# Two lower levels of a block-triangular inverse computed in folded 64-row tiles, in an RWKV-7 recurrence of a hybrid decoder layer

**Trace summary.** How to read it: one execution, slowest core, us unless ns; L and a number is a source line. 1 busy time by engine, 2 the same in 40 slices (tenths; PEclk the granted TensorE clock), 3 DMA queues, 4 the chain that set the end, 5 groups by cost and what they waited for, 6 DMA issues and landing times. The chain is left out here.

```text
span 1510.1 us, 29226 instructions; the slowest of 8 cores (1500.7 to 1510.1 us)
## 1 busy us (share of the span) xinstructions
PE 1374.7 (91%) x11499; PEld 1009.2 (67%) x11499; DVE 982.9 (65%) x1783; ACT 739.5 (49%) x1397; POOL 450.4 (30%) x596
## 2 busy tenths in 40 slices
PE   5887989999999999999995379999999997999987
PEld 5883454846475465746483168898888994888853
DVE  3686555545552555555523588989869867999872
ACT  2332323433233333433214748888768654777741
POOL 1103304112221403121103321232313221898931
PEclk9999999999999999999997559999969998999999
DMA  8961131121413131121113122322111143856101
GB/s 277 303 216 56 63 85 63 42 93 43 105 43 113 63 88 60 51 94 46 57 54 90 30 58 53 82 53 75 46 29 43 21 101 91 198 132 175 58 2 56
DMA packets 106325, 128.73 MB, mean 85 GB/s; under 512 B 49574, under 2 KB 84489, under 8 KB 101545
## 3 DMA queue, kind: packets, MB, share of 16 engines
q1 hardware_dynamic: 105965, 126.79, 29.4%
q0 software_dynamic: 224, 0.08, 0.2%
HBM read 90.83 MB, written 36.00 MB: 84 GB/s over the span
## 5 line engine op out<-in xcount | busy, mean ns | idle before, releaser
L511 PE MATMUL pmm<-hh,wh 128*128 128x512 f16 (+2 forms) x824 | 262.2, 332 | 17.2 <-ACT hh L588 8.3
L511 PE MATMUL pmm<-hl,wh 128*128 128x512 f16 (+2 forms) x824 | 262.3, 332 | 0.0
L511 PE MATMUL pmm<-hh,wl 128*128 128x512 f16 (+2 forms) x824 | 262.2, 332 | 0.0
L700 DVE RECIPROCAL stdb<-stdb 128x512 f32<-128x512 f32 (+1 forms) x48 | 122.5, 2553 | 141.5 <-ACT stdb L638 141.5
L798 POOL CAST stage<-qn 128x512 f16<-128x512 f32 (+1 forms) x48 | 24.1, 503 | 490.1 <-DVE qn L706 490.1
L2245 ACT ACTIVATE p<-psc,kfac,sc 128x512 f32<-128x512 f32 x160 | 124.2, 777 | 49.8 <-PE psc L2335 49.0
L511 PEld LDWEIGHTS pmm<-hh,wh 128*128 128x128 f16 x824 | 81.0, 98 | 91.0 <-ACT hh L588 14.2
L2220 POOL TENSOR_TENSOR plo<-p 128x512 f16<-128x512 f32 x116 | 133.6, 1179 | 17.8 <-ACT p L2245 17.6
L511 PEld LDWEIGHTS pmm<-hl,wh 128*128 128x128 f16 x824 | 80.9, 98 | 73.6 <-issue 11.6
L511 PEld LDWEIGHTS pmm<-hh,wl 128*128 128x128 f16 x824 | 81.0, 98 | 68.1 <-issue 1.9
L2431 DVE TENSOR_REDUCE kfac<-pm 128x1 f32<-128x512 f32 x160 | 104.8, 684 | 16.6 <-PE pm L2294 15.6
(11 more groups left out here) (387 smaller groups left out, 3499.4 us busy)
## 6 DMA issues: line engine op xcount, KB each, us to landing
xt<-in_x SPq DMA_DIRECT2D x32, 512.0 KB, 9.6
wst<-in_w_in SPq DMA_DIRECT2D x8, 1860.0 KB, 16.9
adaw<-in_ada_w SPq DMA_DIRECT2D x8, 1536.0 KB, 15.6
scratch_z<-stage SPq DMA_DIRECT2D x40, 256.0 KB, 2.0
scratch_v<-vst SPq DMA_DIRECT2D x8, 1040.0 KB, 6.3
v<-scratch_v SPq DMA_DIRECT2D x8, 1040.0 KB
scratch_k<-stage SPq DMA_DIRECT2D x32, 256.0 KB, 2.5
zf<-scratch_z SPq DMA_DIRECT2D x16, 256.0 KB, 3.0
```

The costliest lines, as they stand in the source:

```text
L511: mm = nc.tensor.matmul(out, lhs(l, k), rhs(r, k), start=(k == 0 and c == 0), stop=(k == KT - 1 and c == 2))
L700: nc.vector.reciprocal(stdb[:, t], stdb[:, t]).then_inc(qk_rec, 1)
```

**Timings so far.**

| quantity | value |
|---|---|
| time, median of 3 runs | 1513.77 us (1511.82 to 1516.64) |
| profiled execution, its own time | 1511.85 us |
| span of the profiled execution, slowest core | 1510.1 us (cores 1500.7 to 1510.1) |
| TensorE busy | 1374.7 us, 91% of the span |
| VectorE busy | 982.9 us, 65% |
| ScalarE busy | 739.5 us, 49% |
| GpSimd busy | 450.4 us, 30% |
| mean granted TensorE clock, all cores | 0.955 to 0.959 |

**Task.**

```python
SEQ, RWKV_HEADS, HEAD_DIM = 4096, 4, 64

def rwkv7_time_mix(z, mu, w0, w2, a0, a2, k_k, k_a, r_k, ln_g, ln_b):
    ...
    log_w = -DECAY_SCALE * jax.nn.sigmoid(w0 + jnp.tanh(wd) @ w2)
    a = jax.nn.sigmoid(a0 + ad @ a2)
    kk = (k * k_k).reshape(B, S, RWKV_HEADS, HEAD_DIM)
    kk = kk / jnp.maximum(jnp.linalg.norm(kk, axis=-1, keepdims=True), 1e-12)
    k = k * (1.0 + (a - 1.0) * k_a)
    ...
    def step(state, inp):
        r_t, w_t, k_t, v_t, kk_t, a_t = inp
        sa = jnp.einsum('bhij,bhj->bhi', state, -kk_t)
        state = (state * w_t[:, :, None, :]
                 + sa[..., :, None] * (kk_t * a_t)[:, :, None, :]
                 + v_t[..., :, None] * k_t[:, :, None, :])
        return state, jnp.einsum('bhij,bhj->bhi', state, r_t)
    ...

def reference(x, c, ...):
    for l in range(DEPTH):                      # DEPTH = 1
        mod = jax.nn.silu(c) @ ada_w[l] + ada_b[l]
        shift, scale, gate = jnp.split(mod[:, None, :], 3, axis=-1)
        h = rms_norm(x, norm_pre[l]) * (1.0 + scale) + shift
        u = h @ w_in[l]
        q, k, v, f_logit, z_rwkv, p_pool, g = jnp.split(u, IN_IDX, axis=-1)
        y_fox = fox_attention(q, k, v, f_logit, fox_q_gain[l], fox_k_gain[l], fox_f_bias[l])
        y_rwkv = rwkv7_time_mix(z_rwkv, ...)
        y_pool = multiscale_pool(p_pool, pool_w[l], pool_scale[l])
        y = jnp.concatenate([y_fox, y_rwkv, y_pool], axis=-1) * jax.nn.silu(g)
        x = x + gate * rms_norm(y @ w_out[l], norm_post[l])
    return x
```

**Modification.**

`X` held a full 128x128 matrix for each head. Now it holds the two diagonal 64x64 blocks folded on top of one another: rows 0 to 63 with columns 0 to 63, and rows 64 to 127 with columns 64 to 127, in 64 columns (`folded`). At levels 0 and 1 each product of 128x128 weights with 64 columns becomes two products of 64x64 weights with 32 columns, one on each diagonal quarter of TensorE's array (`tile_rows`), so 8 matmul instructions of the source instead of 4 for each call. `T`'s copies, the masked copies into `X` and the transposes cover half the columns; the first transpose goes to a tile of its own, `XF`, and since `XT` is no longer written in full, GpSimd zeroes it once (`clears`). Two orders change as well: TensorE's `k_scores(n + 1, 0)` moves from between the two `joined` calls of level 0 to behind `right_side(n, 1)`, and ScalarE's `gates(n + 4)` moves behind `t_out(n + 1, 0, 1)`.

```diff
--- before.py
+++ after.py
@@ -907,7 +907,8 @@
     bkt = sb("bkt", [P, 2, CB, 4, P])
     vt = sb("vt", [P, 2, CB, 2 * P])
     bon = sb("bon", [P, H])
-    X = sb("X", [P, 2, CB, H, C])
+    X = sb("X", [P, 2, CB, H, HC])
+    XF = sb("XF", [P, CB, H, HC])
     T = sb("T", [P, CB, H, HC])
     dA = sb("dA", [DN * Q, DB * DB + P])
     dX = sb("dX", [DN * Q, DB * DB + P])
@@ -928,7 +929,7 @@
     onesf = sb("onesr", [P, C])
     floor = sb("floor", [P, 1])
     mA = sb("mA", [P, 2, 2, C], I32)
-    mN = sb("mN", [P, 2, HC], I32)
+    mN = sb("mN", [P, 2, HC // 2], I32)
     lng, lnb = m.lng, m.lnb
     pwb = sb("pwb", [P, 2, P])
     front = [ps(f"front{c}", (P, 2, 512)) for c in range(CB)]
@@ -959,7 +960,7 @@
     psc, mf = early[:, 1792:1792 + 2 * P], late[:, 7 * P:8 * P]
 
     cst, par, par_late, cstep, dset = sem("cst"), sem("par"), sem("par_late"), sem("cstep"), sem("dset")
-    factor_set, zeros, pw_set, akr_zero = sem("factor_set"), sem("zeros"), sem("pw_set"), sem("akr_zero")
+    factor_set, zeros, pw_set, clears = sem("factor_set"), sem("zeros"), sem("pw_set"), sem("clears")
     z_in, v_in = ([sem(f"{n}{s}") for s in range(2)] for n in ("z_in", "v_in"))
     r_in, p_in = sem("r_in"), sem("p_in")
 
@@ -1028,6 +1029,18 @@
     def flat(t):
         return t.rearrange("p h t -> p (h t)")
 
+    def folded(r):
+        return slice(r.start % HC, r.start % HC + r.stop - r.start)
+
+    def left_half(t, l):
+        return t.rearrange("p h (b two x) -> p h b two x", two=2, x=DB << l)[:, :, :, 0, :]
+
+    def tile_rows(j):
+        return slice(j * HC, (j + 1) * HC)
+
+    def below_of(c, l):
+        return T[:, c, :, :] if l == NL - 1 else flat(T[:, c, :, :])[:, 0:H * HC // 2].rearrange("p (h t) -> p h t", h=H)
+
     def rows(h):
 
         return slice((h % 2) * HD, (h % 2) * HD + HD)
@@ -1091,7 +1104,7 @@
             past(sp, x_out, b, 16)
             for j in range(DN):
                 r = slice(j * DB, (j + 1) * DB)
-                sp.dma_start(X[r, b % 2, :, :, r].rearrange("p c h j -> p (c h) j"), m.DX[j].rearrange("g i j -> i g j"))\
+                sp.dma_start(X[r, b % 2, :, :, folded(r)].rearrange("p c h j -> p (c h) j"), m.DX[j].rearrange("g i j -> i g j"))\
                     .then_inc(x_in.sem, 16)
 
         load_z(0)
@@ -1242,7 +1255,9 @@
             chain(nc.gpsimd.memset(f[:, :, 0:nn], 1.0))
             keep(f, -nn, [[-2 * nn, nb], [0, 2 * nn]], 1)
             keep(f, 2 * nn - 1, [[2 * nn, nb], [0, 2 * nn]], -1)
-            chain(nc.gpsimd.tensor_copy(mN[:, l, :].rearrange("p (b x) -> p b x", x=nn), f[:, :, 0:nn]))
+            for j in range(2):
+                r = tile_rows(j)
+                chain(nc.gpsimd.tensor_copy(mN[r, l, :].rearrange("p (b x) -> p b x", x=nn), f[r, j * nb // 2:(j + 1) * nb // 2, 0:nn]))
         pool.sem_inc(cst, 1)
         nc.gpsimd.memset(rowf, TOP).then_inc(row_step, 1)
         for row, f in ((1, 32.0), (2, 1.0 / 32)):
@@ -1265,8 +1280,9 @@
                 decay_between(n + 4)
                 r_k(n + 4)
             if n == -3:
-                nc.gpsimd.memset(akr[:], 0.0).then_inc(akr_zero, 1)
-                nc.gpsimd.memset(rkr[:], 0.0).then_inc(akr_zero, 1)
+                nc.gpsimd.memset(XT[:], 0.0).then_inc(clears, 1)
+                nc.gpsimd.memset(akr[:], 0.0).then_inc(clears, 1)
+                nc.gpsimd.memset(rkr[:], 0.0).then_inc(clears, 1)
             if own(n - 2):
                 scaled(n - 2)
             if n == BLOCKS - 3:
@@ -1377,8 +1393,9 @@
         def t_out(b, l, c):
 
             r = slice(HC, C) if l == NL - 1 else slice(0, P)
+            w = HC if l == NL - 1 else HC // 2
             past(act, t_mm, b, at(l, c))
-            activate(flat(T[r, c, :, :]), bank[4 + c][r, 0:H * HC], ACT.Copy).then_inc(t_d.sem, 1)
+            activate(flat(T[r, c, :, :])[:, 0:H * w], bank[4 + c][r, 0:H * w], ACT.Copy).then_inc(t_d.sem, 1)
 
         def last_corner(b, c):
 
@@ -1455,10 +1472,10 @@
                 deviation_log(n - 2)
             if there(n + 1):
                 t_out(n + 1, 0, 0)
+            if there(n + 1):
+                t_out(n + 1, 0, 1)
             if there(n + 4):
                 gates(n + 4)
-            if there(n + 1):
-                t_out(n + 1, 0, 1)
             if normed(n - 1):
                 negative_mean(n - 1)
                 centred_square(n - 1, 0)
@@ -1607,11 +1624,13 @@
             past(pe, x_d, b, at(l, c))
             for h in range(H):
                 if l < NL - 1:
-                    left = X[:, b % 2, c, h, :].rearrange("p (b two x) -> p b two x", two=2, x=DB << l)[:, :, 0, :]
-                    g = mm(bank[4 + c][:, h * HC:(h + 1) * HC], abr[:, b % 3, c, h, :], left, start=True, stop=True)
+                    left = left_half(X[:, b % 2, c, :, :], l)
+                    for j in range(2):
+                        r = tile_rows(j)
+                        g = mm(bank[4 + c][r, h * HC // 2:(h + 1) * HC // 2], abr[r, b % 3, c, h, r], left[r, h, :, :], start=True, stop=True)
                 else:
                     g = mm(bank[4 + c][HC:C, h * HC:(h + 1) * HC], abr[0:HC, b % 3, c, h, HC:C],
-                           X[0:HC, b % 2, c, h, 0:HC], start=True, stop=True)
+                           X[0:HC, b % 2, c, h, :], start=True, stop=True)
             g.then_inc(t_mm.sem, 1)
 
         def joined(b, l, c):
@@ -1620,7 +1639,9 @@
             D = bank[4 + c][:, H * HC:2 * H * HC]
             for h in range(H):
                 if l < NL - 1:
-                    g = mm(D[:, h * HC:(h + 1) * HC], XT[:, b % 2, c, h, :], T[:, c, h, :], start=True, stop=True)
+                    for j in range(2):
+                        r = tile_rows(j)
+                        g = mm(D[r, h * HC // 2:(h + 1) * HC // 2], XF[r, c, h, :] if l == 0 else XT[r, b % 2, c, h, r], below_of(c, l)[r, h, :], start=True, stop=True)
                 else:
                     g = mm(D[0:HC, h * HC:(h + 1) * HC], T[HC:C, c, h, :], XT[HC:C, b % 2, c, h, HC:C], start=True, stop=True)
             g.then_inc(d_mm.sem, 1)
@@ -1639,6 +1660,8 @@
 
         def solve(n, c):
 
+            if n == 0 and c == 0:
+                pe.wait_ge(clears, 3)
             past(pe, x_d, n, at(NL, CB - 1))
             past(pe, r_d, n, c + 1)
             for h in range(H):
@@ -1712,10 +1735,11 @@
             if there(n + 1):
                 below(n + 1, 0, 1)
                 joined(n + 1, 0, 0)
-                k_scores(n + 1, 0)
                 joined(n + 1, 0, 1)
             if there(n):
                 right_side(n, 1)
+            if there(n + 1):
+                k_scores(n + 1, 0)
             if n == BLOCKS - 1:
                 look(pe, 2)
             if there(n + 1):
@@ -1829,25 +1853,27 @@
             past(dve, x_in, b, 16 * DN)
             past(dve, u_mm, b - 2, CB)
             for c in range(CB):
-                nc.vector.transpose(XT[:, b % 2, c, :, :], X[:, b % 2, c, :, :]).then_inc(x_d.sem, 1)
+                nc.vector.transpose(XF[:, c, :, :], X[:, b % 2, c, :, :]).then_inc(x_d.sem, 1)
 
         def halves(l):
 
-            return mN[:, l, :].rearrange("p (b x) -> p b x", x=DB << l).unsqueeze(1).to_broadcast([P, H, P // (2 * DB << l), DB << l])
+            return mN[:, l, :].rearrange("p (b x) -> p b x", x=DB << l).unsqueeze(1).to_broadcast([P, H, HC // (2 * DB << l), DB << l])
 
         def widened(b, l, c):
 
             past(dve, d_mm, b, at(l, c))
-            D = bank[4 + c][:, H * HC:2 * H * HC]
-            left = X[:, b % 2, c, :, :].rearrange("p h (b two x) -> p h b two x", two=2, x=DB << l)[:, :, :, 0, :]
+            D = bank[4 + c][:, H * HC:H * HC + H * HC // 2]
+            left = left_half(X[:, b % 2, c, :, :], l)
             done(low_d, b, at(l, c), copy_if(left, halves(l), D.rearrange("p (h b x) -> p h b x", h=H, x=DB << l)))
             if l == 0:
-                g = nc.vector.transpose(XT[:, b % 2, c, :, :], X[:, b % 2, c, :, :])
+                for j in range(2):
+                    r = tile_rows(j)
+                    g = nc.vector.transpose(XT[r, b % 2, c, :, r], X[r, b % 2, c, :, :])
             else:
                 for j in range(2):
                     lo = slice(j * HC, j * HC + 32)
                     hi = slice(j * HC + 32, j * HC + 64)
-                    g = nc.vector.transpose(XT[lo, b % 2, c, :, hi], X[hi, b % 2, c, :, lo])
+                    g = nc.vector.transpose(XT[lo, b % 2, c, :, hi], X[hi, b % 2, c, :, 0:32])
             g.then_inc(x_d.sem, 1)
 
         def state_passed(n, c):
@@ -1963,7 +1989,7 @@
             if there(n + 4):
                 operands(n + 4)
             if n == -2:
-                dve.wait_ge(akr_zero, 2)
+                dve.wait_ge(clears, 3)
                 dve.wait_ge(par_late, 16 * nlate)
                 chain(tt(pwb[:], pwb[:], psc[:].rearrange("p (k j) -> p k j", k=2), ALU.mult))
                 for g, wn in enumerate(WINDOWS):
```

**After the run.** Run time went up by 6.0%.

The changed kernel is slower: 1606.8 us median of 4 executions (1597.53 to 1661.63) against 1515.2 us for the kernel before on the same chip, a ratio of 1.0597 with a 95% interval of 1.0512 to 1.0682. The profiled execution took 1598.49 us. (Single executions of any kernel are disturbed, with all cores of a die slower; the ratios leave those out, medians and ranges don't.)

The account below looks back on a forecast made before the run. The prediction took TensorE to bound the recurrence, with VectorE and ScalarE right behind. Savings of 9 us in the last four steps and 8 us in some 11 full steps summed to 17 us, giving 1497 us, 1478 to 1528 in 8 of 10 cases.

Parts of the forecast that it names:

- TensorE sets the pace, VectorE and ScalarE stand right behind it: Full recurrence step: TensorE busy 22.94 of 23.0 us, VectorE with 21.27 us of work, ScalarE with 19.23 us.
- A folded group takes 0.6 us instead of 0.95: TensorE, levels 0 and 1: 16 folded matmuls at 0.04 us each, saving 0.35 us in each of 8 groups, 2.8 us a step.
- The work saved is worth 17 us, of it 0.7 us in a full step: Recurrence: 0.7 us kept in some 11 full steps, 8 us; 2.3 us in each of the last four, 9 us.
- The gates behind the second T let ScalarE hand over the level 1 copies late: Full steps: gates wait for the second T, ScalarE idles a microsecond or more, level 1 copies come later; 0.7 us kept.
- The clock is the strongest way to a slower kernel, with three more falls of 12 us, 36 us, and a chance of slower of 0.22: Recurrence: TensorE waiting for ScalarE could fall to 0.50 clock three more times, 12 us each, 1533 us; slower: 0.22.

**Why the prediction was wrong.**

The main cause is TensorE's granted clock. It is at half in a part of every step of the recurrence: over 15 steps it is 0.72 on the mean, against 0.97 before. Those steps take 431.64 us instead of 344.65. The price of the half clock, estimated as time times missing share of the clock, is 121 us against 10 before; where the same work was traced at both levels this estimate was a sixth to a third too high (39.4 us for 34.1 measured, 5.2 for 3.9), so some 80 to 95 us more go to the clock. That price is why a change that takes work from TensorE made the kernel 6.0% slower. The proof is the changed kernel with 12 useless 128x128 products put into the longest wait of each step: it does more and was 62 us faster than the changed kernel, 1536.04 against 1598.49 us, at clocks of 0.946 to 0.959 instead of 0.888 to 0.896, while in the step that was traced in both the product behind the wait started no earlier: 3.99 us behind the start of the group ahead of it in either.

Step by step:

- *TensorE sets the pace, VectorE and ScalarE stand right behind it.* Right. It is also what turned against the change: with about 20 us of work on VectorE and 19 us on ScalarE in a step, time taken from TensorE comes out partly as idle time.
- *A folded group takes 0.6 us instead of 0.95.* Right in direction, too careful: it takes 0.49 us. The saving was added up as 0.35 us for each of 8 groups, 2.8 us a step; measured are 8 * (0.95 - 0.49) = 3.7 us of TensorE's work.
- *The work saved is worth 17 us, of it 0.7 us in a full step.* Nearly right for steps at full clock. With the gates put back, the first three steps, all at full clock, took 20.49, 21.38 and 21.75 us instead of 21.90, 22.41 and 22.85, so 1.0 to 1.4 us a step. In the changed kernel itself, with its waits, 23 us are left by the estimate for the clock, and 9 us or fewer when that is scaled to the measured pairs.
- *The gates behind the second T let ScalarE hand over the level 1 copies late.* Right, and much under-sized: "a microsecond or more" of idle ScalarE became up to 3.2 us of idle TensorE, 26.8 us in 12 waits instead of 1.4 us in 2. The two orders alone, without folded tiles, made the kernel 5.4% slower; of the 15 steps' 427.64 us, 81 us go to the clock by the estimate, and at least 12 us more than before to the waits as such. I had the late copies in hand and counted them only among the reasons to keep 0.7 of the 2.8 us. I should have laid ScalarE's list of work behind the gates beside TensorE's: gates, factor of k and norm of block n+4 and more lie between the second T and the level 1 copies, 1043.28 - 1035.84 = 7.4 us in one traced step, and TensorE had about 4 us of work for that time.
- *The clock is the strongest way to a slower kernel, with three more falls of 12 us, 36 us, and a chance of slower of 0.22.* This is the step that failed. That a wait for ScalarE's copies is followed by half clock was right: before, a wait of 1.17 us was followed by some 25 us of it. But I took the fall for a rare event. The wait comes back in 12 of the 15 steps, and all 15 had a mean clock of 0.82 or less. In the step traced closely the fall was smaller than I had it: some 10 us of half clock, and 3.9 us of time against the same step with the useless products. In the number of steps the term was far too small, in the cost of one rather too large. And a part of the loss needs no late copies: in the last three of the 15 steps there are no gates and TensorE doesn't wait for T, yet they took 83.54 us at a clock of 0.57 instead of 59.21 us at 1.00. There the clock fell at a wait of 1.74 us for VectorE. With the two orders changed and no folded tiles the same three steps took 59.78 us at 1.00, so this part, 24 of the 87 us, comes with the folded tiles. The prediction had no term for it.

So folding alone is enough to lose. With the gates alone put back to their old place the kernel was 3.2% slower than before, and with both orders as before, the folded tiles alone, also 3.2%, by the two of its six executions that can be compared. Issued twice, so that TensorE had fewer gaps, the folded products kept the clock at 0.947 to 0.957, and two executions took 1530.25 and 1533.53 us, some 1.3% above the kernel before. So narrow products as such don't bring it down; that TensorE is left with too little to do would explain this run. It doesn't explain another: with two wide products put in front of each folded group TensorE was busy for 398.79 of 400.85 us, and the clock still fell, on some cores for three steps on end and on others not. What beside gaps decides the clock stays open, and so does how the 3.2% divide.

The Trainium skill tells of a kernel that cycles through the banks of PSUM, in TensorE: Matmul & The Clock Gate, section "A second HAM failure mode: psum-queue depth-cycling": its TensorE pauses briefly but often between groups of matmuls, so it swings between its two clock levels, and pays for each swing. The trace agrees for the first 12 steps of the changed kernel, one of which goes 1.00, 0.50, 1.00 within 27.61 us, behind a wait of 2.87 us; the run with wide products added, whose clock fell in a step with TensorE busy for 26.58 of 26.58 us, shows that pauses aren't the only way there.

**What to carry to other kernels.**

Where TensorE is the busiest engine by a small margin, less work for it isn't a gain until the next engine is relieved as well: look at what it will wait for, in each iteration, and at what its granted clock did behind the waits that the trace already has. A wait that recurs in a loop is to be priced in every iteration, with the fall of the clock that one such wait showed as a rough bound for each. And an engine's order of work is to be moved only with a list of what then stands between the moved piece and the next hand-over: here a swap of two neighbours in ScalarE's order, with one group moved on TensorE, cost 5.4%. Two variants are best compared iteration by iteration: it was the last three steps, in which the moved piece is absent, that told the folded tiles' part from the orders' part.

**What the runs showed of the hardware.**

- Folded products on alternating diagonal quarters start every 0.49 / 16 = 0.031 us in the profile's records, against 0.95 / 8 = 0.12 us for records of full 128x128 weights; the former have 32 columns, the latter 64. Where the shapes alternate it takes longer: with wide products added, a pair of 4 wide and 16 folded records took 1.17 us, and 4 * 0.12 + 0.49 would be 0.97 us. The Trainium skill says in TensorEngine Tiling (Array Packing), section "Key Properties", that a change of the tiling mode drains the engine; no run here separates a drain from the rest.
- The clock fell at or behind single waits of 1.17 us (kernel before), 1.74 and 2.87 us (changed kernel). A clock at half can stay there while TensorE is shown as busy for 98% of the time: 27.66 of 28.22 us in a step at 0.50. The busy share of the profile doesn't tell whether the clock comes back.
- The cores of one execution part ways: the same three steps took 65.0 us on one core and 99.1 us on another.
